# Hymba-style hybrid layer on eight cores: first transfers in another order, and one add of the first input stage on GpSimd

**Profile.** How to read it: one execution, slowest core, us unless ns; L and a number is a source line. 1 busy time by engine, 2 the same in 40 slices (tenths; PEclk the granted TensorE clock), 3 DMA queues, 4 the chain that set the end, 5 groups by cost and what they waited for, 6 DMA issues and landing times.

```text
span 4080.4 us, 72076 instructions; the slowest of 8 cores (4044.2 to 4080.4 us)
## 1 busy us (share of the span) xinstructions
PE 3915.4 (96%) x23590; PEld 2045.7 (50%) x23590; DVE 1928.4 (47%) x4961; ACT 1630.0 (40%) x3479; POOL 947.1 (23%) x1301
## 2 busy tenths in 40 slices
PE   4799899999999999999999999999999999999999
PEld 2444454565554445445456655444544446665544
DVE  3654454455552245445455555224545445555521
ACT  3464456344330026555644433003655563233300
POOL 2443330122210053333021211005333311111100
PEclk8999999999999999999999999999999999999999
DMA  8344410643319931011023211993101100110264
GB/s 220 81 80 67 76 46 20 198 124 110 89 50 219 228 109 30 23 36 36 38 98 120 99 42 47 213 234 92 38 15 35 36 22 22 42 42 22 76 190 149
DMA packets 199342, 358.34 MB, mean 88 GB/s; under 512 B 81088, under 2 KB 130624, under 8 KB 184384
## 3 DMA queue, kind: packets, MB, share of 16 engines
q1 hardware_dynamic: 182768, 318.01, 26.9%
q0 software_dynamic: 16208, 35.72, 6.0%
HBM read 278.25 MB, written 102.76 MB: 93 GB/s over the span
## 4 chain that ended last, share of the span: by engine, by line
PE 83%; DMA 5%; SPq 4%; DVE 3%; issue 3%; ACT 2%; POOL 1%; DVEq 0%; ACTq 0%; POOLq 0%
PE PP L1094 16%; PE PP L1190 12%; PE PP L680 10%; PE PP L762 8%; PE PP L724 8%; PE PP L775 7%; PE PP L947 7%; PE PP L988 6%; SPq L154 4%; PE PP L800 2%; DMA xnd<-arena 1%; DMA arena<-c_rope 1%; PE PP L1058 1%; PE PP L1061 1%; DMA y<-arena 1%
## 5 line engine op out<-in xcount | busy, mean ns | idle before, releaser
L769 ACT ACTIVATE arena<-PP 128x1024 bf16<-128x1024 f32 x768 | 770.4, 1025 | 154.5 <-PE PP L762 153.1
L1094 PE MATMUL PP<-WR,hT 128*128 128x512 bf16 x3072 | 696.2, 379 | 0.2
L1190 PE MATMUL PP<-WR,mixT 128*128 128x512 bf16 x3072 | 669.5, 381 | 9.7 <-DVE arena L1163 9.6
L680 PE MATMUL PP<-WR,hT 128*128 128x512 bf16 (+1 forms) x3072 | 571.5, 328 | 11.1 <-DMA WR<-w_A 9.9
L1190 PEld LDWEIGHTS PP<-WR,mixT 128*128 128x128 bf16 x3072 | 300.8, 98 | 374.8 <-issue 18.7
L762 PE MATMUL PP<-mixT 128*128 128x512 bf16 x1536 | 458.9, 381 | 7.6 <-ACT arena L769 6.4
L775 PE MATMUL PP<-arena,mixT 128*128 128x512 bf16 x1536 | 458.4, 380 | 2.3 <-ACT arena L769 2.3
L1094 PEld LDWEIGHTS PP<-WR,hT 128*128 128x128 bf16 x3072 | 298.7, 98 | 320.5 <-issue 1.0
L724 PE MATMUL PP<-hT,WR 128*128 128x512 bf16 x1536 | 409.8, 382 | 34.7 <-DMA WR<-w_Z 21.9
L680 PEld LDWEIGHTS PP<-WR,hT 128*128 128x128 bf16 x3072 | 298.3, 98 | 244.6 <-issue 15.8
L658 POOL TENSOR_TENSOR mixT<-arena 128x384 f32<-128x384 f32 (+1 forms) x192 | 196.3, 1023 | 907.8 <-DVE arena L639 869.2
(11 more groups left out here) (156 smaller groups left out, 4438.0 us busy)
## 6 DMA issues: line engine op xcount, KB each, us to landing
arena<-x SPq DMA_DIRECT2D x192, 256.0 KB, 5.0
y<-arena SPq DMA_DIRECT2D x192, 256.0 KB, 5.2
mixT<-x SPq DMA_DIRECT2D x38, 1024.0 KB, 7.0
arena<-c_rope SPq DMA_DIRECT2D x192, 128.0 KB, 2.0
WR<-wd_OUT SPq DMA_DIRECT2D x12, 2048.0 KB, 9.7
xnd<-arena SPq DMA_DIRECT2D x32, 512.0 KB, 2.9
WR<-wd_QKV SPq DMA_DIRECT2D x8, 2048.0 KB, 8.2
WR<-wd_OZ SPq DMA_DIRECT2D x8, 2048.0 KB, 8.1
```

The costliest lines, as they stand in the source:

```text
L680: S.group('pe', [(lambda kc=kc: P.matmul(pv[:, 0:ncol], hT[:, kc, T * 128:(T + 1) * 128], W[:, kc, c0:c0 + ncol], start=(kc == 0), stop=(k ...
L769: S.op('act', lambda: A.activation(PT[t % NPT].ap, spair[t % 2][:, 0:1024], AF.Exp, scale=128.0 ** -0.5), reads=spn[t % 2], writes=[PT[t % ...
L1094: S.group('pe', [(lambda kc=kc: P.matmul(bank(b), hT[:, kc, csl(c)], W[:, kc, 0:512], start=(kc == 0), stop=(kc == KC - 1))) for kc in ran ...
L1190: S.group('pe', [(lambda kc=kc: P.matmul(bank(b), mixT[:, kc, csl(T)], W[:, kc, 0:512], start=(kc == 0), stop=(kc == KC - 1))) for kc in r ...
```

**Starting point.**

| what | value |
|---|---|
| time, median of 3 | 4069.55 us (4062.42 to 4496.65) |
| time of the profiled execution | 4081.78 us |
| its span on the slowest core (core 6) | 4080.4 us (the other cores 4044.2 to 4058.5) |
| PE busy | 3915.4 us (96%) |
| DVE busy | 1928.4 us (47%) |
| ACT busy | 1630.0 us (40%) |
| GpSimd (POOL) busy | 947.1 us (23%) |
| granted TensorE clock, mean of core 6 | 0.991 |
| DMA | 358.34 MB, mean 88 GB/s |

**Computes.**

```python
def hybrid_layer(x, ...):                        # x (B, 2048, 2048)
    h = rmsnorm(x, norm_g)
    proj = h @ w_in                              # 6672 columns
    aq, ak, av, az, mq, mk, mv, mo, mz, gates = split(proj)
    # group A: 8 query heads, 2 kv heads, head_dim 128
    aq = apply_axial_rope(rmsnorm(aq, q_norm_g), cos, sin)
    ak = apply_axial_rope(rmsnorm(ak, k_norm_g), cos, sin)
    attn_out = blocked_gqa_attention(aq, ak, av) * silu(az)
    # group B: bidirectional mLSTM, 4 heads, chunkwise
    hm = sigmoid(mo) * (h_fwd + h_bwd)
    mlstm_out = rmsnorm(hm, mlstm_norm_g) * silu(mz)
    return x + concat([attn_out, mlstm_out]) @ w_out

# rotary: x * cos + rot * sin, rot = [-x2, x1, -x4, x3] of the four quarters
```

**Change tried.** The first transfers are two tiles of x, then AB0 (which waits for tile 1 of x), then tiles 2 to 4 of x (which wait for AB0). Z0 is issued in token tile 1 behind tile 4 of x, and A1 in token tile 6 behind tile 9 of x, where both were issued together at a modelled time of 18000 ns. The gate products of the first sequence's first pass follow token tiles 5, 8 and 11 instead of 3, 7 and 11. In the first input stage (`s_ == 0 and p == 0`) the two rotated parts are added by GpSimd instead of DVE.

```diff
--- before.py
+++ after.py
@@ -401,7 +401,7 @@
                     wq[q].pop(0)
                 keys = ['W%d%s' % (slot, z) for z in place[tag][1:]]
                 if tag[1] == 0 and tag[0][:3] != 'OUT':
-                    S.dma('pool', w_cols(tag), wsrc[tag[0]], writes=keys, sem='wr%d%s' % (slot, keys[0][2]))
+                    S.dma('pool', w_cols(tag), wsrc[tag[0]], reads=w_after[0], writes=keys, sem='wr%d%s' % (slot, keys[0][2]))
                 else:
                     S.dma('sp', w_cols(tag), wd[tag[0]], reads=['D' + tag[0]], writes=keys, sem='wh%d%s' % (slot, keys[0][2]))
 
@@ -410,6 +410,8 @@
             return WR[slot][:, :, (0 if half[0] == 'a' else 256):(512 if half[-1] == 'b' else 256)]
 
         wsaved = set()
+
+        w_after = [[]]
 
         def w_rel(tag):
             for h_ in place[tag][1:]:
@@ -669,7 +671,8 @@
                 S.op('pool', lambda: G.tensor_tensor(st[:, c_rs:c_rs + nh], st[:, c_rl:c_rl + nh],
                                                      nhalf.to_broadcast([128, nh]), ALU.pow),
                      reads=['rlq%d' % r, 'const'], writes=['rsq%d' % r])
-                S.op('dve', lambda: V.tensor_tensor(t13, t13, t23, ALU.add), reads=[t1[r], t2[r]], writes=[t1[r]])
+                eng = 'pool' if s_ == 0 and p == 0 else 'dve'
+                S.op(eng, lambda: S.E[eng].tensor_tensor(t13, t13, t23, ALU.add), reads=[t1[r], t2[r]], writes=[t1[r]])
 
             def last():
                 S.op('pool', lambda: G.tensor_tensor(qr[T % 4].ap[:, 0:nh, :], t13,
@@ -1229,10 +1232,14 @@
                         tile_b(T + 2)
                     if T + 3 < NT:
                         tile_a(T + 3)
+                    if T in (1, 6):
+                        w_after[0] = [xin[(T + 3) % 5]]
+                        wfree['1a' if T == 1 else '1b'] = True
+                        w_try()
                     unit(T)
-                    if T % 4 == 3 and T < 12:
+                    if T % 3 == 2 and 4 < T < 12:
                         for hh in range(2):
-                            for cost, fn in z_unit(s_, 0, 4 * hh + T // 4, 6 + hh):
+                            for cost, fn in z_unit(s_, 0, 4 * hh + T // 3 - 1, 6 + hh):
                                 F.pe(cost, fn)
             else:
                 for T in range(NT):
@@ -1242,17 +1249,18 @@
         S.op('act', lambda: A.activation(st[:, 80:81], st[:, 81:82], AF.Tanh),
              reads=['warm'], writes=['warm2'])
         consts()
-        for T in range(3):
+        for T in range(2):
             pa_load(T)
         wfree['1a'] = wfree['1b'] = False
+        w_after[0] = [xin[1]]
         w_try()
         consts2()
         rope_load(0)
         rope_load(1)
-        for T in range(3, 5):
+        for T in range(2, 5):
             pa_load(T, ['W0a'])
-        F.at(18000, lambda: (wfree.update({'1a': True, '1b': True}), w_try()))
         S.op('pool', lambda: G.memset(Wg[:, :, :], 0.0), writes=['Wg'])
+        w_after[0] = []
         F.at(60000, lambda: S.dma('pool', Wg[:, :, 0:16], wsrc['G'], writes=['Wg'], sem='cst2'))
         for s_ in range(nseq):
             first_pass(s_)
```

**After the run.** Run time stayed within half a per cent, down by 0.46%.

The changed kernel takes 4052.76 us (median of 6) against 4070.35 us of the kernel before in the same comparison. The ratio is 0.9954, with a 95% interval of 0.9938 to 0.997, so the change gives 0.46%, about 19 us (the medians alone differ by 17.6 us). Predicted were 36 us.

A forecast was written before the change was run, and what follows sets the result against it. PE bounds the whole span (3915.4 of 4080.4 us busy), but in the first 200 us waits for data, then is paced by DVE. Gains 7 + 22 + 3 + 4 = 36 us: 4069.55 to about 4034 us, range 4014 to 4056.

The forecast's parts named there:

- the three terms: In the first 200 us: new first transfers 7 us, Z0 wait 22 us with 3 us of clock, moved add 4 us.
- the Z0 term: Before the first gate product: Z0, issued at about 35 us, lands before use; 22 us of PE waiting and 3 of clock gone.
- The strongest way to no gain: First input stage: x, Z0, A1 and weight saves collide, PE waits for x, GpSimd's add delays transposes; end about 4070 us.
- The head: First transfers: with two tiles of x ahead of AB0, the first four token tiles end 6 to 8 us earlier; counted 7.
- The clock: Behind the Z0 wait, where 14 matmuls take 5.84 us at a fallen clock: about 3 us gained.
- The add: First input stage, DVE pacing: moving 577 ns in each of some 12 tiles to GpSimd gives at most 7 us, counted 4.
- The later stall: Around 172 to 190 us, DMA 0.98 busy and PE 7.72 of 18 us: left as it is, the same transfers meeting there.

**Why the prediction came out right, with half the gain.**

The change reorders the first transfers (two tiles of x, then the first weights AB0, then more x, with the gate weights Z0 behind them), moves the gate products later, and puts one add on GpSimd. The time fell from 4070.35 to 4052.76 us, ratio 0.9954. The prediction was 4034 us with a range of 4014 to 4056 us: the direction and the range hold, and the gain was foretold about twice too large. That the sum fell into the range is in part luck: the range allowed a gain of 14 to 56 us, the time lies 3 us from its slow end, and of the three terms one has the wrong sign.

**Main cause.** PE no longer stands idle for 19 to 22 us, waiting for the gate weights Z0, before the first gate product. With Z0, A1 (the weights of the next two query heads, which had been issued right behind Z0) and the gate products moved alone, and the first transfers and the add as before, attention's first product with V came at 179.6 us as a mean over the cores, where it came at 189.9 us before and at 180.3 us with the whole change; the mean span of the cores fell by 14.3 us. The later use was needed for this as much as the earlier issue: with the whole change Z0 was issued 14 us earlier but landed only 5.5 us earlier (at 70.7 us instead of 76.1, means over the cores), since it took 22.7 us to land where it had taken 13.8; with the three moves alone it landed at 66.9 us. Before, PE had run out of other work at about 56 us, so with the gate products where they were it would still have waited 11 to 15 us, by an estimate from these numbers. They now come two token tiles later, and that work fills part of the time. A1 left the stretch as well, and no run tells what each of the three moves gives by itself.

**The step that failed: the size of the Z0 term.** The prediction said that 22 us of waiting and 3 us of slow clock would be gone because Z0, issued at about 35 us, would have landed by its first use, three tiles later. It was issued at 45.6 to 49.9 us and its first use came two tiles later (behind tile 5 instead of 3); it had landed by then. But from 35 to 85 us the DMA was already full (share 1.01 before, 0.96 after), and the prediction took the stall away without asking what the DMA would then deliver late. The wait turned into one or two waits for the 128 KB rope tables, 7.8 and 4.8 us on the slowest core; one of these tables took 17.13 us to land. Measured in place of the 25 us: 10 us by attention's first product, 14 us by mean spans. Two runs show that it matters what is under way beside Z0. When tiles of x were let go earlier, by taking away a needless wait, Z0 took 38.2 instead of 23.6 us to land, PE waited 9.4 us for it, and attention's first product came 3.3 us later. When the 2 MB save of AB0 was moved out of the stretch, Z0 landed in 15.7 us and attention's first product came 6.6 us earlier. The strongest way to no gain that the prediction named, collisions of x, weights and saves, was thus real, and took about half of this term.

The Trainium skill's page "DMA: Bandwidth & Descriptors", section "Issuing engines are not separate DMA queues", says that transfers started by different engines run on the same 16 DMA engines and interleave. The traces agree: Z0, issued by GpSimd, took 15.7, 23.6 or 38.2 us to land in three kernels that differ in what SyncE had issued beside it.

**The head: wrong by sign.** The prediction gave 7 us to the new head, with two tiles of x there by 10 us, AB0 by 24 us and tile 2 of x by 27 us. They came at 14.4, 32.0 and 38.8 us. Each stage waits for the one before to land, and the DMA ran at 0.62 and 0.10 of its time in between, while before all were under way together. PE's first transposes moved from 27.4 to 17.7 us, but the product of the second token tile from 40.0 to 45.3 us (slowest cores). With the first transfers put back, attention's first product came 3.0 us earlier and the mean span fell by 4.1 us; with the new first transfers alone in the kernel before, they came out 2.9 us later and 1.6 us higher. So the head costs about 3 us, give or take one or two.

**The clock: moved, not given back.** Before, with PE idle from 54.1 to 76.0 us, the granted clock was 0.75 from 55 to 60 us and 0.50 from 60 to 80 us. After, it was 0.64 and 0.68 from 40 to 50 us, around and behind the wait of 4.6 us for tile 2 of x, and 0.50 from 70 to 75 us, at the end of and behind that of 7.8 us for the rope table. Over 35 to 85 us its mean rose from 0.76 to 0.84 only. Half speed is the 1.2 GHz of the engine's two levels, full speed its 2.4 GHz.

**The add: less than counted.** The prediction counted 4 us, as DVE was busy 23.22 of 30 us where the data was there. With the add put back on DVE attention's first product came 0.7 us later, and the mean span rose by 2.5 us. Between two kernels with the first transfers as before, which differ in the add only, it was 2.3 us and 3.5 us. DVE is spared 577 ns a tile, but on GpSimd the add took 1050 ns, in the same chain from rotation to transpose. Where between 1 and 4 us it lies stays open: that is the scatter of these measurements.

**The later stall: as forecast.** At the start of attention PE still waits for a transposed tile to be copied: 12.2 us before on the slowest core, 9.7 us after.

The terms add up: 10 us from Z0, A1 and the gate products, less 3 for the head, plus 1 or 2 for the add, make 8 to 9 us, and attention's first product came 9.6 us earlier. The seven cores other than core 6 ended 9.7 us earlier in the two profiles (means 4052.3 and 4042.6 us). Over all timed executions the mean span is 12 to 14 us lower than that of the kernel before in the later comparisons (4054.6 and 4056.0 us), so what is gained by attention is kept; where the 3 or 4 us more come from is open. The ratio shows about 19 us; it goes by the slowest core and rests on four executions of each kernel. By the same measure the kernel before had medians of 4063.1 us (21 executions) and 4065.5 us (9) in the later comparisons, 12 and 14 us above the 4051.3 us of the change; so 12 to 14 us is the better figure for the gain, and 36 us was further off than the ratio says. Core 6 before, at 4080.4 us in the profile, lost 9.6 us in the output projection. A similar loss, 13.1 us, appeared in the profile of the kernel with only Z0, A1 and the gate products moved, so I count it as scatter and not as an effect of the change; that the change has no part in it wasn't tested.

**What to carry to other kernels.**

A stall on one transfer in a stretch where the DMA is full is not worth its length: sum the bytes up to the point of first use, and ask what else then arrives late. Issuing a load 14 us earlier brought it 5.5 us earlier here. Taking 2 MB out of the stretch gave 6.6 us, where letting tiles of x go earlier cost 3.3 us. Don't stage loads one behind the other unless the first alone lets an engine do work worth the gap. And judge a change in the first per cent of a kernel by a mark right behind it on all cores, since the time of the slowest core can move by as much from other causes.

**What the runs showed of the hardware that was not expected.**

A transfer of 128 KB took 17.13 us from issue to landing with a 2 MB save, 1 MB tiles of x and the weights Z0 under way; the median of the rope tables over the first 200 us of the kernel before was 3.4 us.

In the output projection one core in some executions waits for its own stores of y. On core 6 before, the slowest core of its execution, DVE's add there (who ended its idle time, us and times) shows:

```profile
  PE PP L1190: 375.2, 139
  DMA y<-arena: 142.4, 50
```

PE lost 9.6 us to it. On core 1 of the same execution DVE had 18.6 us in 8 such waits, and PE lost nothing. On core 2 after the change, where PE didn't wait for it either:

```profile
  PE PP L1193: 454.3, 174
  DMA y<-arena: 46.9, 15
```

With Z0, A1 and the gate products moved alone, core 7 had 170.1 us in 56 such waits, PE lost 13.1 us, and the core was the slowest at 4071.2 us. What slows these stores on one core was not looked into.
